# Hybrid decoder layer on eight cores: memory key and value units interleaved with the C output units, value slots reassigned, one split moved ahead of the keys' norm

## The edit

- The order of units behind the values of C1 is changed: mk and mv units stand between the outputs 12 to 15 and around the xq units. The memory norm and the scaling of the memory keys come behind xq, and attentions 12 to 15 are hosted by v C1 3, mk 0, mv 0 and mk 1, in the banks 0 and 1, whose sums of outputs 0 to 7 are copied away (ab_part) beforehand.
- The values of C1 get a slot of their own (slot 4, until mv 1), and the slot of C0's values joins the ring behind output 8. The slots of the keys and one of the high parts join one unit earlier.
- The memory is read and squared in halves, two blocks of it at v C1 2 and 3 and two at mv 0 and mv 1.
- The norm of the keys (root, reciprocals, scaling of the B values) is done at va and not at the last v B unit, behind the split of k 0.
- Five products of the ones go to bank 7 before the first unit.
- The output is stored by two DMAs of 256 KB, one from ScalarE and one from SyncE, in place of four from SyncE.

```diff
@@ -75,8 +75,8 @@
     plan += [("v", V_C1, i) for i in range(4)]
-    plan += [("mk", 0), ("mk", 1), ("out", 12), ("mk", 2), ("out", 13), ("mk", 3), ("out", 14)]
-    plan += [("mv", 0), ("out", 15), ("mv", 1)] + [("xq", i) for i in range(4)] + [("mv", 2), ("mv", 3)]
+    plan += [("mk", 0), ("out", 12), ("mv", 0), ("out", 13), ("mk", 1), ("out", 14), ("mv", 1), ("out", 15)]
+    plan += [("mk", 2)] + [("xq", i) for i in range(4)] + [("mk", 3), ("mv", 2), ("mv", 3)]
     plan += [("xo", i) for i in range(X_HEADS)]
@@ -96,19 +96,20 @@
 BESIDE = {v: w for v, w in zip(SPLITS, SPLITS[1:])}
-BESIDE[AT["xq", 1]] = BESIDE.pop(AT["mv", 2])
...
 HOST.update({AT["k", n + 1]: n for n in range(FIRST_B, FIRST_C1)})
-HOST.update({AT["mk", n - FIRST_C1]: n for n in range(FIRST_C1, ATTENTIONS)})
+HOST.update({AT["v", V_C1, 3]: 12, AT["mk", 0]: 13, AT["mv", 0]: 14, AT["mk", 1]: 15})
 HOST_OF = {n: v for v, n in HOST.items()}
-SCORES_AT = {(v, 1 if n < FIRST_B else 0): n for v, n in HOST.items()}
-TURN_AT = {(v, 2 if FIRST_B <= n < FIRST_C1 else 3): n for v, n in HOST.items()}
+SCORES_AT = {(HOST_OF[n], 1 if n < FIRST_B or n == 13 else 0): n for n in range(ATTENTIONS)}
+TURN_AT = {(HOST_OF[n], 3 if n < FIRST_B or n == 12 else 2): n for n in range(13)}
+TURN_AT.update({(AT["out", n - 1], 3): n for n in range(13, ATTENTIONS)})
 MIX_AT = {(AT["q", 1, n], 3): n for n in range(FIRST_B)}
 MIX_AT.update({(HOST_OF[n], 3): n for n in range(FIRST_B, FIRST_C1)})
-MIX_AT.update({(HOST_OF[n + 1], 0): n for n in range(FIRST_C1, ATTENTIONS - 1)})
-MIX_AT[AT["out", 14], 3] = ATTENTIONS - 1
+MIX_AT.update({(AT["mk", 0], 1): 12, (AT["mv", 0], 0): 13, (AT["mk", 1], 0): 14, (AT["mv", 1], 0): 15})
+OUTPUTS_AT = {v: n for (v, _), n in MIX_AT.items() if n >= FIRST_C1}
@@ -117,15 +118,15 @@
 AB_AT, AB_NORM_AT = AT["k", 8], AT["q", 3, 1]
-MEM_AT = {AT["v", V_C1, i]: i for i in range(4)}
-MEM_NORM_AT = AT["mk", 3]
-C_NORM_AT = AT["out", 15]
-N_KEY, N_BA, N_MEM, N_C, N_H1, N_H2 = range(1, 7)
+AB_DONE_AT = AT["out", 7]
+MEM_AT = {AT["v", V_C1, 2]: 0, AT["v", V_C1, 3]: 1, AT["mv", 0]: 2, AT["mv", 1]: 3}
+N_KEY, N_BA, N_C, N_MEM, N_H1, N_H2 = range(1, 7)
...
 A_HI, A_LO = (0, 1, 2, 3), (4, 5, 6, 7)
+VALUES_C1 = A_LO[0]
 VALUES_B, VALUES_C, MISC, HEADS, TABLES, KEY_SLOT = 8, 9, 10, 11, 12, 13
@@ -135,11 +136,16 @@
     SLOT_FREE[A_HI[_i]] = SLOT_FREE[A_LO[_i]] = AT["v", V_C1, _i] + 1
-SLOT_FREE[VALUES_B] = AT["out", 14] + 1
-SLOT_FREE[VALUES_C] = AT["mv", 0] + 1
-SLOT_FREE[HI_SLOTS[0]] = SLOT_FREE[HI_SLOTS[1]] = SLOT_FREE[KEY_SLOT] = AT["mv", 3] + 1
+SLOT_FREE[VALUES_B] = AT["mk", 1] + 1
+SLOT_FREE[VALUES_C] = AT["out", 8] + 1
+SLOT_FREE[VALUES_C1] = AT["mv", 1] + 1
+SLOT_FREE[KEY_SLOT] = AT["mv", 2] + 1
+for _u in (AT["mv", 2], AT["mv", 3]):
+    SLOT_FREE[HI_SLOTS[SPLIT_AT[_u] % HI]] = _u + 1
 SLOT_FREE[TABLES] = AT["xo", 0] + 1
 SLOT_FREE[HEADS] = AT["down", 0, 0] + 1
+WARM = 5
...
@@ -251,7 +258,10 @@
         squares = bias
-        mem_sum, mem_part = squares_sum[:, :MEM_LEN], squares_sum[:, MEM_LEN:]
+        mem_squares = grid(chunk[:, 1, :], MEM_LEN)
+        mem_sum = squares_sum[:, :MEM_LEN]
+        ab_part = [chunk[:, 0, :], own[:, 0:8, :].rearrange("p a n -> p (a n)")]
         km_hi, km_lo = grid(slot(KEY_SLOT, 0, 2 * WIDE), MEM_LEN), grid(slot(KEY_SLOT, 2 * WIDE, 2 * WIDE), MEM_LEN)
...
@@ -394,12 +409,10 @@
                     sp.dma_start(gain_row[0:1, :], final_gain).then_inc(gain_row_landed, 16)
-            for b in range(2):
-                sp.wait_ge(y_done[b], 1)
-                for half in range(2):
-                    t = 2 * b + half
-                    sp.dma_start(out[:, quarter(t)], y[half_rows(half), b, :]).then_inc(out_stored, 16)
-            sp.wait_ge(out_stored, 64)
+            sp.wait_ge(y_done[1], 1)
+            store(sp, 1, stored_by_sp)
+            sp.wait_ge(stored_by_sp, 16)
+            sp.wait_ge(stored_by_act, 16)
...
@@ -534,6 +537,18 @@
                     copy_turned(n)
+                if v in MEM_AT:
+                    i = MEM_AT[v]
+                    act.wait_ge(mem_landed[i], 16)
+                    for two in range(2):
+                        if i or two:
+                            act.wait_ge(mem_summed, 2 * i + two)
+                        nc.scalar.activation(mem_squares, mem_raw[i][:, 2 * two:2 * two + 2, :], ACT.Square)\
+                            .then_inc(mem_squared, 1)
+                        for t in (2 * two, 2 * two + 1):
+                            k = 4 * i + t
+                            nc.scalar.activation(mem_hi[i][:, t, :], mem_raw[i][:, t, :], ACT.Copy,
+                                                 scale=gain[:, G_MEM + k:G_MEM + k + 1]).then_inc(mem_hi_done, 1)
                 if step == ("k", FIRST_B):
@@ -544,7 +559,7 @@
                         queries(0)
-                if step == ("v", V_B, 3):
+                if step == ("va", 0):
                     root(N_KEY, (rstd_key, ps[:, 7, :]), (rstd_col, ps[:, 6, :KEY_BLOCKS]), features=D_MODEL)
...
@@ -792,36 +810,50 @@
                     nc.vector.tensor_tensor(g[j % 2], probs[:, HALF:], probs[:, :HALF], ALU.mult).then_inc(g_done, 1)
-                if v in MEM_AT:
-                    i = MEM_AT[v]
-                    for t in range(4):
-                        k = 4 * i + t
-                        dve.wait_ge(mem_hi_done, k + 1)
-                        if t == 0:
-                            dve.wait_ge(mem_squared, i + 1)
-                        nc.vector.scalar_tensor_tensor(mem_lo[i][:, t, :], mem_raw[i][:, t, :],
-                                                       gain[:, G_MEM + k:G_MEM + k + 1],
-                                                       mem_hi[i][:, t, :].bitcast(F32), ALU.mult, ALU.subtract)\
-                            .then_inc(mem_lo_done, 1)
-                    part = chunks.rearrange("p (k n) -> p n k", n=MEM_LEN)
-                    if i == 0:
-                        nc.vector.reduce_sum(mem_sum, part, AX_X).then_inc(mem_summed, 1)
-                    else:
-                        settle(nc.vector.reduce_sum(mem_part, part, AX_X))
-                        nc.vector.tensor_tensor(mem_sum, mem_part, mem_sum, ALU.add).then_inc(mem_summed, 1)
-                if step == ("mv", 1):
+                if step == ("xq", 0):
                     for b in range(2):
...
                     split_lo(BESIDE[v])
+                if v in OUTPUTS_AT:
+                    outputs(OUTPUTS_AT[v])
+                if v in HOST and HOST[v] >= FIRST_C1:
+                    softmax(HOST[v])
                 if v in HOST:
...
                         keys_lo(n + 1)
-                    outputs(n)
+                    if n < FIRST_C1:
+                        outputs(n)
+                if step == ("mv", 1):
+                    dve.wait_ge(out_copied, ATTENTIONS)
+                    settle(nc.vector.tensor_tensor(grid(probs, OWN), heads[:, 8:16, :], heads[:, 8:16, :], ALU.mult))
+                    settle(nc.vector.reduce_sum(rstd_now, probs.rearrange("p (k n) -> p n k", n=OWN), AX_X))
+                    nc.vector.tensor_copy(rstd_last, rstd_now).then_inc(tok_squared, 1)
+                if v in MEM_AT:
+                    i = MEM_AT[v]
+                    for two in range(2):
+                        dve.wait_ge(mem_squared, 2 * i + two + 1)
+                        if i or two:
+                            for t in range(2):
+                                last = nc.vector.tensor_tensor(mem_sum, mem_squares[:, t, :], mem_sum, ALU.add)
+                                if t == 0:
+                                    settle(last)
+                        else:
+                            last = nc.vector.tensor_tensor(mem_sum, mem_squares[:, 0, :], mem_squares[:, 1, :], ALU.add)
+                        last.then_inc(mem_summed, 1)
+                        dve.wait_ge(mem_summed, 2 * i + two + 1)
+                        for t in (2 * two, 2 * two + 1):
+                            k = 4 * i + t
+                            dve.wait_ge(mem_hi_done, k + 1)
+                            nc.vector.scalar_tensor_tensor(mem_lo[i][:, t, :], mem_raw[i][:, t, :],
+                                                           gain[:, G_MEM + k:G_MEM + k + 1],
+                                                           mem_hi[i][:, t, :].bitcast(F32), ALU.mult, ALU.subtract)\
+                                .then_inc(mem_lo_done, 1)
                 if step == ("k", FIRST_B):
@@ -832,10 +864,9 @@
                     nc.vector.tensor_tensor(own[:, :, :], h, per_feature(G_MIX, KT), ALU.mult).then_inc(own_ready, 1)
-                if step == ("v", V_B, 3):
+                if step == ("va", 0):
                     invert(N_KEY, rstd_col, rstd_key)
                     copy_values(V_B)
-                if step == ("va", 0):
                     dve.wait_ge(w_used, v + 1)
...
@@ -961,7 +986,8 @@
-                    values_ready(V_C1)
+                    pe.wait_ge(ab_by_act, 1)
```

(112 more changed lines are left out.)

## The program it belongs to

```python
D_MODEL = 2048; SEQ = 512; MEM_LEN = 256; X_HEADS = 4; X_HEAD_DIM = 128; D_FF = 5632
def hybrid_mixer(a, w_in, sinks, gain_a, gain_b, gain_c, w_out):
    proj = a @ w_in
    qa, ka, va, qb, kb, vb, qc, kc, vc = jnp.split(proj, offsets, axis=-1)
    ...   # oa: sliding window with sinks (8 heads); ob: blocks of 256 (8 heads); oc: dilated mixture (16 heads)
    y = jnp.concatenate([rmsnorm(oa, gain_a), rmsnorm(ob, gain_b), rmsnorm(oc, gain_c)], axis=-1)
    return y @ w_out

def memory_cross_attn(h, mem_n, wq, wk, wv, wo):
    q, k, v = h @ wq, mem_n @ wk, mem_n @ wv     # each split into 4 heads of 128
    p = jax.nn.softmax(q k^T * X_HEAD_DIM ** -0.5, axis=-1)
    return (p v) @ wo

def swiglu(h, w_gate, w_up, w_down):
    return (jax.nn.silu(h @ w_gate) * (h @ w_up)) @ w_down

h = x
h = h + hybrid_mixer(rmsnorm(h, norm_mix), ...)
h = h + memory_cross_attn(rmsnorm(h, norm_xattn), rmsnorm(mem, norm_mem), ...)
h = h + swiglu(rmsnorm(h, norm_ffn), ...)
return rmsnorm(h, norm_final)
```

## The kernel as it stood

| what | value |
|---|---|
| time, median of 3 runs | 797.33 us (794.91 to 797.7) |
| the profiled execution, its own time | 791.17 us |
| its span on the slowest core (core 3) | 789.4 us |
| spans of all cores | 785.2 to 789.4 us |
| PE busy | 663.7 us (84%) |
| DVE, ACT busy | 217.2 us, 171.4 us |
| read from HBM | 226.15 MB, 287 GB/s over the span |

### Profiler output for the unedited kernel

The page is one execution under the profiler, slowest core; times in us unless marked ns, Lnnn a source line. Parts: engine busy times, 40 slices in busy tenths (PEclk is TensorE's granted clock), DMA queues, the critical chain, the costliest instruction groups (busy, mean ns, idle before and its releaser), DMA issues.

```text
span 789.4 us, 9351 instructions; the slowest of 8 cores (785.2 to 789.4 us)
## 1 busy us (share of the span) xinstructions
PE 663.7 (84%) x4044; PEld 448.9 (57%) x4044; DVE 217.2 (28%) x380; ACT 171.4 (22%) x276; POOL 9.2 (1%) x22
## 2 busy tenths in 40 slices
PE   4997999999999999999989996666676666666675
PEld 3887777788778888887746653232333232323331
DVE  4845244334534337457531000000000000000000
ACT  5743332322332244444321000000000000000011
POOL 0000000000000000000000000000000000000000
PEclk9999999999999999999999999999999999999999
DMA  8994955453888537998999999999999999999995
GB/s 228 301 335 172 313 203 187 165 186 124 283 268 284 182 142 240 344 339 263 324 340 345 346 328 338 349 343 348 329 344 344 344 338 340 337 350 344 327 342 157
DMA packets 35947, 227.29 MB, mean 288 GB/s; under 512 B 4417, under 2 KB 4673, under 8 KB 9921
## 3 DMA queue, kind: packets, MB, share of 16 engines
q1 hardware_dynamic: 34882, 223.54, 84.4%
q0 software_dynamic: 1024, 3.15, 1.3%
HBM read 226.15 MB, written 0.52 MB: 287 GB/s over the span
## 4 chain that ended last, share of the span: by engine, by line
PE 51%; DMA 38%; DVE 1%; ACT 1%; issue 0%; ACTq 0%
DMA raw<-stream 38%; PE ps L1075 10%; PE ps L952 9%; PE ps L954 9%; PE ps L953 9%; PE ps L1090 7%; PE ps L1001 1%; PE ps L1116 1%; PE ps L1119 1%; PE ps L1118 1%; PE ps L979 1%; PE ps L1210 0%; PE ps L1271 0%; DVE slot L673 0%; PE ps L1152 0%
## 5 line engine op out<-in xcount | busy, mean ns | idle before, releaser
L1075 PE MATMUL ps<-raw,own 128*64 128x256 f32 x1728 | 207.7, 386 | 74.9 <-DMA raw<-stream 74.2
L1075 PEld LDWEIGHTS ps<-raw,own 128*64 128x64 f32 x1728 | 122.0, 137 | 157.7 <-DMA raw<-stream 91.1
L952 PE MATMUL ps<-slot 128*128 128x512 f32 (+2 forms) x432 | 162.6, 376 | 15.1 <-DVE slot L667 10.6
L954 PE MATMUL ps<-slot 128*128 128x512 f32 (+2 forms) x432 | 158.4, 367 | 0.0
L953 PE MATMUL ps<-slot 128*128 128x512 f32 (+2 forms) x432 | 158.4, 367 | 0.0
L1090 PE MATMUL ps<-raw 128*64 128x512 f32 x352 | 93.2, 602 | 25.5 <-DMA raw<-stream 25.4
L952 PEld LDWEIGHTS ps<-slot 128*128 128x128 f32 x432 | 82.4, 191 | 34.3 <-issue 18.9
L789 DVE TENSOR_TENSOR raw<-ps,rstd_tok 128x512 f32<-128x512 f32 x11 | 7.6, 692 | 325.8 <-PE ps L1210 325.8
L954 PEld LDWEIGHTS ps<-slot 128*128 128x128 f32 x432 | 82.3, 190 | 10.7
L953 PEld LDWEIGHTS ps<-slot 128*128 128x128 f32 x432 | 82.4, 191 | 9.6
L612 ACT ACTIVATE raw<-ps 128x512 f32<-128x512 f32 x11 | 6.6, 597 | 303.8 <-PE ps L1075 303.8
(11 more groups left out here) (145 smaller groups left out, 379.1 us busy)
## 6 DMA issues: line engine op xcount, KB each, us to landing
raw<-stream SPq DMA_DIRECT2D x200, 1024.0 KB, 32.4
raw<-stream SPq DMA_DIRECT2D x24, 256.0 KB, 15.4
raw<-x_keys SPq DMA_DIRECT2D x3, 1024.0 KB, 14.9
raw<-mem SPq DMA_DIRECT2D x4, 512.0 KB, 5.7
raw<-bias_table POOLq DMA_DIRECT2D x8, 192.0 KB, 6.2
raw<-x_keys SPq DMA_DIRECT2D x4, 256.0 KB, 7.0
raw<-bias_table POOLq DMA_DIRECT2D x4, 256.0 KB, 2.9
raw<-x_own SPq DMA_DIRECT2D x1, 512.0 KB, 14.5
```

The costliest lines, as they stand in the source:

```text
L952: mm(out, l_hi, r_hi, start=start, stop=False)
L954: return mm(out, l_lo, r_hi, start=False, stop=stop)
L1075: last = mm(ps[half_rows(half), bank, first:first + HALF], own[:, k, :], ring(v, raw=True)[:, cols], start=k == 0, stop=k == KT - 1)
```

## Timing with the edit

Faster: a run takes 0.58% less time than it did.

The changed kernel takes 0.9942 of the time of the kernel before (95% interval 0.9923 to 0.996). Of 797.3 us that is 4.6 us, so about 792.7 us. The medians over all executions, 796.82 and 797.32 us, lie closer together, because in part of the executions some cores ran 20 us or more longer at a lower granted clock; the ratio leaves these out, and of every profile only the cores without that delay are read (after the change cores 0 to 5, with spans of 779.6 to 786.4 us; core 0, with 782.5 us, where one core is shown). Before, all cores lay between 785.2 and 789.4 us.

What follows compares the result with a forecast made beforehand. TensorE with a full ring limits at about 100 to 320 us, DMA at 341 GB/s from about 365 us. Gains 4.5 + 1.5 + 2 + 1.5 = 9.5 us take 797.3 to 787.8 us, range 780 to 794.

Steps and rivals of the forecast that it cites:

- the end is the last standstill of the stream plus the bytes left: Whole kernel: it ends at the last moment the weight stream stood still plus the time for the bytes left.
- The early slot and the memory slots: Back stretch: slot freed behind output 8 and memory slots returned sooner save 4.5 of 6.8 us of stream standstill.
- The new order as a danger: 330 to 400 us: TensorE waits 10 us or more for VectorE, front gains are lost, 802 us; chance of slower 0.05.
- k 0, where 1.5 us of a wait of 3.95 us were counted as gain: Front: the 3.95 us wait for k 0's low part goes, but only its first quarter's length, 1.5 us, counts.
- The copy of va's sums: Front: stays behind the same reciprocals, still comes at about 67 us, and TensorE needs it behind k 0's first quarter.
- The products on constants: Start: the first quarter of products runs at half rate; these save at most half of that window, taken as 2 us.
- The stores: End: four stores issued in 2.42 us become two from two queues, gaining 1.5 us.

## Afterwards

### Why the prediction was wrong

The prediction was 9.5 us faster (787.8 us, chance of faster 0.82), and the measured gain is 4.6 us, to about 792.7 us: the right direction, inside the stated range of 780 to 794 us, and a little under half the size. The main cause of the measured outcome is that the gain comes from the front of the kernel and the order of units behind it gives part of it back. Moving the keys' norm behind the split of k 0 alone took the kernel to 0.9943 of its time, as much as the whole change (0.9942). With the products on constants and the two stores added, in the old order of units, it was 0.9908. The new order of memory and C units loses 5.8 us in mk 0 (13.0 us in place of 7.2), the first memory key unit, and 3.7 us more up to the end of mv 3 (69.1 in place of 65.4). With only the copies of the C1 values moved ahead of the second memory block on both engines, mk 0 took 8.5 us and the kernel 0.990 of the time before. The measured terms fit: 5.3 us from k 0, 1.0 from the products on constants and 1.3 from the stores are 7.6 us, beside 7.3 us measured for the three together in the old order; the new order of units and slots takes 2.7 us of them back, which leaves 4.6. The products on constants and the stores were not run by themselves; their terms are read from the traces. How much the new order costs is known only roughly, as the intervals of 0.9942 and 0.9908 overlap a little.

That the time fell inside the range is partly luck: the slots and memory order, counted at 4.5 us, gave nothing or less, and k 0, counted at 1.5 us, gave 5.3.

Step by step:

- That the end is the last standstill of the stream plus the bytes left: this held. With the copies of the C1 values moved first, mk 0, in the middle of the kernel, became 4.5 us shorter, and the end came 3.4 us sooner.
- The early slot and the memory slots, 4.5 us: this step failed, against its own model. A slot that is given back early only lets the stream run ahead until the ring is full again, and it was full again before the last standstill. Giving the slot of C0's values back 17 units later, at mv 1, left 0.9945, and 110.5 MB to move at 450 us in place of 110.6. The earlier return of the memory slots was not run by itself; together with the new order of units it cost 2.7 us. The prediction added up the standstills of the stream; only the last one, with what the ring holds at that moment, sets the end.
- The new order as a danger: named, as a wait of 10 us or more for VectorE between 330 and 400 us that leads to 802 us, but put at nothing in the likeliest case. The loss is there, 9.5 us from mk 0 to mv 3, but its longest single wait is another: 3.9 us from 320 us on, for a copy of ScalarE. It did not lead to 802 us, for the front had gained 5.3 us before it, and the last standstill now comes with 127.7 MB to go and no longer with 138 to 141. It was to be seen beforehand in the kernel and the diff: the second memory block stands ahead of the copy of the C1 values in the same unit, and mk 0 needs bank 4 from that copy.
- k 0, where 1.5 us of a wait of 3.95 us were counted as gain: mis-sized, it gave 5.3 us (12.0 to 6.7). Two things were missing. The copy of va's sums was said to stay at about 67 us; on core 3 it came at 61.55 us in place of 67.40, and on core 0 at 62.84 in place of 65.58. Between the reciprocals and this copy VectorE used to wait 1.63 us for the high part of k 0 and then split for 2.29 us; now the split is done before the reciprocals, while VectorE would wait for the root, and TensorE waits only 0.56 us. That is 3.4 us of waiting less. And the wait had a second price, the clock, to which the other 1.9 us fit. In the windows of 65 to 75 us the kernel before was granted 0.50 to 0.92 of the full clock on cores 0 to 3, and the changed one 1.00.
- The products on constants, 2 us: the first B value unit took 12.0 us from its first product in place of 13.0, so 1 us. The mechanism was right, the first products did run at the low clock, but the gain was not the same on all cores: cores 0, 3 and 5 gained 1.8 to 2.1 us, core 2 nothing, and cores 1 and 4 0.3 and 0.5 us (below).
- The stores, 1.5 us: about right, 1.3 us, the time behind the last-but-one unit fell from 9.9 to 8.6 us.

On the clock: among the first products of v B 0, on core 3 before and then on core 3 after (start us, us, engine, line):

```profile
11.12 0.63 PE L953 MATMUL ps<-slot 128*128 128x512 f32 x1
...
11.54 0.63 PE L954 MATMUL ps<-slot 128*128 128x512 f32 x1
```

```profile
8.67 0.40 PE L978 MATMUL ps<-slot 128*128 128x512 f32 x1
8.90 0.39 PE L979 MATMUL ps<-slot 128*128 128x512 f32 x1
```

Before, such products start about 0.43 us apart until 14 us, and after the change, behind products on constants that lasted until 8.1 us, 0.23 us apart from the second one on: that is the low and the high level of the clock, 1.2 and 2.4 GHz. (A window's clock column reads 1.00 there before as well, as the trace of core 3 has its first entry of the clock at 14.2 us; the spacing tells the level.) The Trainium skill, TensorE: Matmul & The Clock Gate, in its part on the HAM clock gate, says that "the default state is throttled, and activity releases the throttle"; the trace agrees, with 0.43 us behind a TensorE that had been idle until 10.55 us, and 0.23 us behind one that had worked. By that rule every stall of TensorE can have a second price behind it. Here it shows too: after the 3.92 us at mk 0 the products took 0.41 us in place of 0.28. But it does not always show: a wait of 2.08 us at mv 2 was followed by a granted clock of 0.66 in the window of 390 to 395 us on core 2, and by 1.00 on core 0. Core 2:

```profile
390.00:395.00 5.00, 5.00 (x16) 3.94 (x15) 3.86 (x6) 3.06 (x3) 0.00 (x0) 0.66 1.00 347
```

What stays open: the 3.7 us between the ends of mk 0 and mv 3 were not taken apart by a run. By the ends of the units the largest part lies in mv 2, which took 9.3 us on cores 0, 1 and 3 and 10.9 us on core 2, where the clock fell, in place of 6.1 us before (with the copies of the C1 values first on both engines, 10.9 us on five of eight cores); xq 0 took 3.9 in place of 2.3 us, and other units became shorter. The trace shows a wait of 2.1 us of mv 2 for its low part. On core 0 ScalarE began the high part at 383.23 us and VectorE the low part at 385.16 us, and the first product came at 387.51 us:

```profile
383.23 1.90 ACT L462 ACTIVATE slot<-raw 128x2048 fp32r<-128x2048 f32 x1
385.16 2.29 DVE L691 TENSOR_TENSOR slot<-raw,slot 128x2048 fp32r<-128x2048 f32 x1 [1.31 <-ACT slot L462]
...
387.51 0.50 PE L977 MATMUL ps<-slot 128*128 128x512 f32 x1 [2.08 <-DVE slot L691]
```

### What to carry to other kernels

Where a ring of buffers feeds a stream that is full at the end, look for the last moment at which the ring held it back, and ask what each change does to that moment; a buffer given back early and full again before then is worth nothing. When work moves into a unit, list what the same engine has to do behind it and who waits for that: here a memory block ahead of a copy made the kernel 3.4 us longer, and the reordering brought nothing to set against it. A fix has to reach every engine that shares the job, as the copy moved on one engine alone only handed the wait to the next product.

### What the runs showed of the hardware

The products on constants did not always keep the clock up. On core 2 after the change they ended at about 7.5 us, the first real product came at 10.59 us behind a wait of 3.13 us, and five products later they took 0.63 us each:

```profile
1.03 6.43 PE L1202 MATMUL ps<-ones 128*128 128x512 f32 x10 [1.03 <-POOL ones L421]
10.59 0.47 PE L977 MATMUL ps<-slot 128*128 128x512 f32 x1 [3.13 <-DVE slot L685]
10.89 0.40 PE L978 MATMUL ps<-slot 128*128 128x512 f32 x1
...
11.94 0.63 PE L979 MATMUL ps<-slot 128*128 128x512 f32 x1
```

That core needed 12.8 us for the first unit, where cores 0, 3 and 5 needed 11.1 to 11.2. On core 3 the wait behind the products on constants was only 0.24 us. But the length of the wait alone does not decide it: on core 5 it was 2.79 us, and the products stayed 0.23 us apart. Cores 1 and 4 needed 12.7 and 12.9 us for another reason: their products stayed at the high level, but they waited again, 1.26 and 1.50 us, in front of the second quarter of the unit. So what a fixed number of such products brings differs from core to core with the time at which the data land.
